# An SSD scan's hand-over to its output projection: a third leading tile, two banks for the norm's spreads, a weight split moved, four state copies reordered

### Which function is being tuned?

```python
def ssd_mixer(h, w_in, conv_w, conv_b, dt_bias, a_log, d_skip, norm_w, w_out):
    ...
    y = ssd_scan(x_ssm, dt, a, bm, cm) + d_skip.astype(f32)[:, None] * x_ssm
    y = y.reshape(b, s, SSD_D_INNER) * jax.nn.silu(z.astype(f32))
    yg = y.reshape(b, s, SSD_GROUPS, SSD_D_INNER // SSD_GROUPS)
    yg = yg * lax.rsqrt(jnp.mean(yg * yg, axis=-1, keepdims=True) + RMS_EPS)
    y = (yg.reshape(b, s, SSD_D_INNER) * norm_w.astype(f32)).astype(h.dtype)
    return y @ w_out
```

### What does the change do?

SSD_OUT leads with three tiles instead of two, and only on the first eight operands: its second panels follow tile by tile. The spreads of the four groups' inverse roots use banks 0 and 1 in turn (with a wait for the earlier group's readers) instead of four banks; tile 2 moves to bank 6. The first spread comes after the scan's last outputs instead of before them, the last one at block 6 instead of 8. In the scan the split of one SSD_OUT panel (the fourth in order) moves from step 12 into the norm's loop (j = 8 on ScalarE, 9 on VectorE). In the first chunk VectorE keeps the state ahead of masking the next weights, and the first reciprocal of step 14 comes after that step's masking. Within the norm's loop the last gating, square, roots and reciprocals move by one or two operands.

```diff
@@ -37,7 +37,7 @@
 
 
 IN_RING = (0, 1, 6, 7, 2, 3)
-OUT_BANKS = {"CONV_OUT": (0, 1, 6, 7, 0, 1, 2, 3), "SSD_OUT": (7, 3, 0, 1, 0, 1, 2, 3)}
+OUT_BANKS = {"CONV_OUT": (0, 1, 6, 7, 0, 1, 2, 3), "SSD_OUT": (7, 3, 6, 1, 0, 1, 2, 3)}
 HELD = 4
 
 
@@ -57,7 +57,7 @@
 
 PHASES = [
     ("NSA_IN", 21, WHOLE, LEAD), ("NSA_OUT", 8, WHOLE, LEAD), ("UP1", 44, WHOLE, LEAD), ("DOWN1", 8, THIRDS, 1),
-    ("SSD_IN", 41, WHOLE, LEAD), ("SSD_OUT", 8, HALVES, 2), ("UP2", 44, WHOLE, LEAD), ("DOWN2", 8, THIRDS, 1),
+    ("SSD_IN", 41, WHOLE, LEAD), ("SSD_OUT", 8, HALVES, LEAD), ("UP2", 44, WHOLE, LEAD), ("DOWN2", 8, THIRDS, 1),
     ("CONV_IN", 24, WHOLE, LEAD), ("CONV_OUT", 8, WHOLE, LEAD), ("UP3", 44, WHOLE, LEAD), ("DOWN3", 8, THIRDS, 1),
 ]
 START, TILES, PARTS, FIRST = {}, {}, {}, {}
@@ -882,22 +882,34 @@
                         mm = block_of(t, p, kb)
                     mm.then_inc(s_pe, 1)
 
-                for p, (off, nb) in enumerate(parts):
-                    for kb in range(nb):
-                        if off + kb < skip or (only is not None and off + kb >= only):
-                            continue
-                        for block_, extra in between:
-                            if block_ == off + kb:
-                                extra()
-                        pe.wait_ge(s_xt, XT[name] + off + kb + 1)
-                        for t in range(head):
-                            if kb == 0:
-                                pe.wait_ge(s_lo, panel(name, t, p) + 1)
-                                if p == 0:
-                                    tile_free(t)
-                            mm = block_of(t, p, kb)
-                            if kb == nb - 1:
-                                mm.then_inc(s_pe, 1)
+                def lead_block(t, p, kb):
+                    if kb == 0:
+                        pe.wait_ge(s_lo, panel(name, t, p) + 1)
+                        if p == 0:
+                            tile_free(t)
+                    mm = block_of(t, p, kb)
+                    if kb == parts[p][1] - 1:
+                        mm.then_inc(s_pe, 1)
+
+                off, nb = parts[0]
+                for kb in range(nb):
+                    if kb < skip or (only is not None and kb >= only):
+                        continue
+                    for block_, extra in between:
+                        if block_ == kb:
+                            extra()
+                    pe.wait_ge(s_xt, XT[name] + kb + 1)
+                    for t in range(head):
+                        lead_block(t, 0, kb)
+                for p in range(1, len(parts)):
+                    off, nb = parts[p]
+                    for t in range(head):
+                        for kb in range(nb):
+                            if off + kb < skip or (only is not None and off + kb >= only):
+                                continue
+                            if t == 0:
+                                pe.wait_ge(s_xt, XT[name] + off + kb + 1)
+                            lead_block(t, p, kb)
                 if only is not None:
                     return
                 held = range(TILES[name] - HELD, TILES[name])
@@ -1235,7 +1247,7 @@
             def spread_group(g):
 
                 for t in range(NT):
-                    mm = pe.matmul(bank[(0, 1, 4, 6)[g]][:, t * P:(t + 1) * P],
+                    mm = pe.matmul(bank[g % 2][:, t * P:(t + 1) * P],
                                    gst[:, 2, 4 * g + t:4 * g + t + 1].to_broadcast([P, P]), ident[:, :],
                                    start=True, stop=True)
                 mm.then_inc(s_gb, 1)
@@ -1243,6 +1255,8 @@
             def spread_ready(g):
 
                 pe.wait_ge(s_gn, g + 1)
+                if g >= 2:
+                    pe.wait_ge(s_hid, KF + 4 * (g - 1))
                 spread_group(g)
 
             def scan_ahead():
@@ -1264,9 +1278,6 @@
                     if G == 2:
                         pe.wait_ge(s_acv, 1)
                     group_sums(G - 2)
-                if G == 4 * NT - 1:
-                    pe.wait_ge(s_xd, 4 * NT)
-                    spread_ready(0)
                 outputs(G)
                 if G == 0:
                     pe.wait_ge(s_ev, EV["UP2"])
@@ -1279,6 +1290,7 @@
                     states(G)
 
             pe.wait_ge(s_xd, 4 * NT)
+            spread_ready(0)
             spread_ready(1)
             group_sums(4 * NT - 2)
 
@@ -1288,7 +1300,7 @@
 
             scan_left = [[(s_stk, 4 * (NT - 1))], [(s_yk, 4 * NT - 1)], [], [], [], [], [(s_yk, 4 * NT)], []]
             project_out("SSD_OUT", yhi, ylo, Q_SSD_POST, scan_left,
-                        between=[(3, step(spread_ready, 2)), (4, last_sums), (8, step(spread_ready, 3))])
+                        between=[(3, step(spread_ready, 2)), (4, last_sums), (6, step(spread_ready, 3))])
             project_in("UP2", Q_F2_PRE, out_banks_left("SSD_OUT"), in_head=tail_norm(Q_SSD_POST, "SSD_OUT"))
 
             def shifted_seam(q, post, out_name, in_name, hi, lo, freed, ada=None):
@@ -1696,8 +1708,6 @@
                     segment_exps(G + 1)
                 if 4 <= G + 1 < 4 * (NT - 1):
                     decay_x(G + 1)
-                if G == 4 * (NT - 1):
-                    weight_hi(st + 40 + SLOTS)
                 if G == 4 * NT - 2:
                     act.activation(small[:, 13:14], small[:, 12:13], ACT.Sqrt)
                     group_roots(0)
@@ -1711,9 +1721,12 @@
             for j in range(NZ):
                 if j == 2:
                     group_roots(2)
+                if j == 4:
                     group_square(4 * NT - 1)
-                if j == 7:
+                if j == 6:
                     group_roots(3)
+                if j == 8:
+                    weight_hi(st + 40 + SLOTS)
                 act.wait_ge(s_hid, KF + j + 1)
                 act.activation(yhi[:, j, :], zb[:, j, :], ACT.Copy).then_inc(s_xh, 1)
             project_out("SSD_OUT", m_x, Q_SSD_POST)
@@ -2368,16 +2381,16 @@
 
             for G in range(4 * NT - 1):
                 c, g = G // 4, G % 4
-                if G == 4 * NT - 2:
-                    inverse_roots(0)
+                if 0 <= G - 1 < 4:
+                    keep_state(G - 1)
                 if 2 <= G + 1 < 4 * NT:
                     weights(G + 1)
-                if 0 <= G - 1 < 4 * (NT - 1):
+                if 4 <= G - 1 < 4 * (NT - 1):
                     keep_state(G - 1)
                 if G == 3:
                     dve.wait_ge(s_cv, 40)
-                if G == 4 * (NT - 1):
-                    weight_lo(st + 40 + SLOTS)
+                if G == 4 * NT - 2:
+                    inverse_roots(0)
                 gated(G)
                 if G + 2 < 4 * NT:
                     x_dt(G + 2)
@@ -2392,13 +2405,16 @@
             for j in range(NZ):
                 g = j // 4
                 if j == 3:
+                    inverse_roots(2)
+                if j == 4:
                     gated(4 * NT - 1)
-                    inverse_roots(2)
+                if j == 8:
+                    inverse_roots(3)
                 if j == 9:
-                    inverse_roots(3)
+                    weight_lo(st + 40 + SLOTS)
                 dve.wait_ge(s_gb, g + 1)
                 dve.scalar_tensor_tensor(out=zb[:, j, :], in0=zb[:, j, :], scalar=col("norm_w", j),
-                                         in1=bank[(0, 1, 4, 6)[g]][:, :], op0=ALU.mult, op1=ALU.mult)\
+                                         in1=bank[g % 2][:, :], op0=ALU.mult, op1=ALU.mult)\
                     .then_inc(s_hid, 1)
                 if j:
                     y_lo(j - 1)
```

### What does the profiler show before the change?

The page is one execution under the profiler, slowest core; times in us unless marked ns, Lnnn a source line. Parts: engine busy times, 40 slices in busy tenths (PEclk is TensorE's granted clock), DMA queues, the critical chain, the costliest instruction groups (busy, mean ns, idle before and its releaser), DMA issues.

```text
span 2123.1 us, 29116 instructions
## 1 busy us (share of the span) xinstructions
PE 2077.5 (98%) x11436; PEld 1724.3 (81%) x11436; DVE 1295.3 (61%) x2288; ACT 867.9 (41%) x1547; POOL 144.2 (7%) x155
## 2 busy tenths in 40 slices
PE   8999999999999999998899999999999999999998
PEld 6877779888888988876789888888988898888887
DVE  5378847877755688637955877766566365333324
ACT  4267754543431354428733544432232244222221
POOL 0000002000000200004602000000110020000001
PEclk9999999999999999999899999999999999999999
DMA  8210002323256333334422333346322223232331
GB/s 273 65 41 21 21 11 84 116 90 100 87 171 216 102 95 107 97 109 152 140 80 70 100 102 97 93 139 235 120 90 90 79 80 100 91 98 90 90 94 64
DMA packets 69592, 217.56 MB, mean 102 GB/s; under 512 B 8016, under 2 KB 11344, under 8 KB 69200
## 3 DMA queue, kind: packets, MB, share of 16 engines
q1 hardware_dynamic: 67440, 209.34, 30.9%
q10 hardware_dynamic: 2016, 6.36, 0.9%
HBM read 212.32 MB, written 2.23 MB: 101 GB/s over the span
## 4 chain that ended last, share of the span: by engine, by line
PE 48%; DVE 2%; ACT 1%; POOL 1%; issue 1%; ACTq 0%; DVEq 0%
PE bank L804 16%; PE bank L808 15%; PE bank L806 15%; POOL h L699 1%; PE bank L749 1%; ACT sqr L1621 0%; PE bank L780 0%; DVE xlo L2433 0%; DVE tmp L2427 0%; PE bank L796 0%; PE bank L1238 0%; PE bank L1231 0%; DVE wlo L1799 0%; DVE tmp L1824 0%; DVE tmp L2547 0%
## 5 line engine op out<-in xcount | busy, mean ns | idle before, releaser
L804 PE MATMUL bank<-xhi,whi 128*128 128x512 f32 (+1 forms) x1848 | 707.3, 383 | 14.4 <-DVE xlo L1813 7.7
L808 PE MATMUL bank<-xhi,wlo 128*128 128x512 f32 (+1 forms) x1848 | 699.5, 378 | 0.0
L806 PE MATMUL bank<-xlo,whi 128*128 128x512 f32 (+1 forms) x1848 | 699.2, 378 | 0.0
L1333 ACT ACTIVATE whi<-raw 128x1024 fp32r<-128x1024 f32 (+1 forms) x321 | 333.4, 1040 | 720.5 <-PE bank L808 695.5
L1799 DVE TENSOR_TENSOR wlo<-raw,whi 128x1024 fp32r<-128x1024 f32 (+1 forms) x321 | 388.0, 1209 | 291.1 <-ACT whi L1333 290.8
L804 PEld LDWEIGHTS bank<-xhi,whi 128*128 128x128 f32 x1848 | 348.3, 188 | 89.8 <-issue 11.9
L808 PEld LDWEIGHTS bank<-xhi,wlo 128*128 128x128 f32 x1848 | 348.2, 188 | 70.0
L806 PEld LDWEIGHTS bank<-xlo,whi 128*128 128x128 f32 x1848 | 348.6, 189 | 67.8
L804 PE MATMUL bank<-hid_hi,whi 128*128 128x512 f32 (+1 forms) x624 | 226.4, 363 | 0.0
L808 PE MATMUL bank<-hid_hi,wlo 128*128 128x512 f32 (+1 forms) x624 | 224.6, 360 | 0.0
L806 PE MATMUL bank<-hid_lo,whi 128*128 128x512 f32 (+1 forms) x624 | 224.6, 360 | 0.0
(11 more groups left out here) (278 smaller groups left out, 2436.3 us busy)
## 6 DMA issues: line engine op xcount, KB each, us to landing
raw<-w SPq DMA_DIRECT2D x297, 512.0 KB, 3.5
ada_w<-w_ada SPq DMA_DIRECT2D x64, 384.0 KB, 4.0
raw<-w SPq DMA_DIRECT2D x24, 384.0 KB, 3.2
row<-cum_rows SPq DMA_DIRECT2D x32, 256.0 KB, 3.6
xbuf<-exp_rows SPq DMA_DIRECT2D x24, 256.0 KB, 3.6
w_k<-w_cmp ACTq DMA_DIRECT2D x1, 2048.0 KB, 11.2
w_v<-w_cmp ACTq DMA_DIRECT2D x1, 2048.0 KB, 7.8
out_t<-h SPq DMA_DIRECT2D x16, 128.0 KB, 1.7
```

Source lines behind the costliest of these rows:

```text
L804: pe.matmul(bk[:, tok], whi[w][:, cols], hi[:, k, tok], start=k == 0, stop=False, skip_group_check=split)
L806: pe.matmul(bk[:, tok], whi[w][:, cols], lo[:, k, tok], start=False, stop=False, skip_group_check=split)
L808: return pe.matmul(bk[:, tok], wlo[w][:, cols], hi[:, k, tok], start=False, stop=last, skip_group_check=split)
L1333: act.activation(whi[g % SLOTS][:, 0:n], raw[g % RAWS][:, 0:n], ACT.Copy).then_inc(s_hi, 1)
```

### How fast was the old version?

| what | before |
|---|---|
| median of 3 runs | 2121.38 us |
| the profiled execution, its time | 2124.82 us |
| its span | 2123.1 us |
| TensorE (PE) busy | 2077.5 us, 98% |
| VectorE (DVE) busy | 1295.3 us, 61% |
| ScalarE (ACT) busy | 867.9 us, 41% |
| GpSimd (POOL) busy | 144.2 us, 7% |
| mean granted TensorE clock | 0.991 |
| the scan, about 968 to 1060 us from the span's start | 92 us |
| the norm's loop on VectorE, first scaling 1055.4 us, last split done 1080.0 us | 24.6 us |

### Faster or slower?

Change in run time: -0.16%.

The changed kernel takes 2120.68 us (median of 21 runs); the kernel before, run beside it, 2123.95 us. The ratio is 0.9984 with a 95% interval of 0.9978 to 0.9990, which is 3.4 us, or 2.1 to 4.7 us. Single runs of either kernel lie up to 8.5 us apart (2117.97 to 2126.43, and 2120.01 to 2128.43), so one profile beside another shows where waits went, and the ratios show what they were worth. The profiled execution took 2119.06 us.

What follows compares the result with a forecast made beforehand. VectorE, nearly always busy, was taken to set the scan's pace. The scan was to end 3 to 3.5 us earlier, less 0.5 us for waits in SSD_OUT: about 3 us, giving 2118.3 us, range 2114.0 to 2122.0.

Steps and rivals of the forecast that it cites:

- The sum: Whole kernel: about 3 us earlier, 2118.3 us; chance 0.36 of faster by over 0.2%, 0.56 of within 0.2%.
- The four copies: First chunk of the scan: VectorE's earlier state copies, about 0.7 us for a filled wait plus 0.8 us for TensorE's release.
- The rest of the change: Split out of the scan 1.21 us, half the reciprocal's 0.90 us wait, less 0.5 us allowed for later waits.
- The failed step: First chunk of the scan: the state copy fills VectorE's 1.51 us wait for the exponentials, worth about 0.7 us.
- half of the 1.66 us wait behind it: First chunk: the earlier copy releases TensorE's state update, shortening VectorE's wait for its outputs; counted at 0.8 us.
- The low clock: First chunk: after waiting 2.41 us TensorE's state update ran at low clock, so VectorE waited 1.66 us for outputs.
- The moved split: One panel's split leaves VectorE's scan for the norm's loop: 1.21 us won in the scan.
- the norm's first reciprocal put behind a masking: End of the scan: the reciprocal behind the next masking hides its wait of 0.90 us, half of it counted.
- The third tile: Start of SSD_OUT: TensorE is already busy all 25.00 us with two tiles, so a third removes no existing idle time.
- the way to the slower side: ScalarE holds the norm's loop, operands come 4 us late, TensorE's clock drops: 2126 us; slower by over 0.2%: chance 0.08.
- The 0.5 us allowed for waits on the last operands and on tile 1's second panel: SSD_OUT's lead: tile 0 may catch up with the norm's loop, tile 1's panel is split late; 0.5 us lost together.

### Why was the prediction right in its sum and wrong in its parts?

The main cause of the 3.4 us is the one reordering that I priced least carefully: VectorE copies each new state of the first chunk ahead of masking the next weights. That alone, on the kernel before, took the time from 2123.67 to 2118.56 us (ratio 0.9975, 0.9966 to 0.9983); everything else without it gave 2124.54 us (1.0001, 0.9992 to 1.0010).

- **The sum**: about 3 us earlier was forecast, 3.4 us measured (interval 2.1 to 4.7). That it came out is luck: two misses of opposite sign met in it. The four copies, counted at 1.5 us, were worth 5.3 us alone (3.6 to 7.2). The rest of the change, counted at 1.2 us (1.21 and 0.45 less 0.5), was worth nothing that shows (from 1.7 us faster to 2.1 slower). The forecast time of 2118.3 us was counted from three runs of the kernel before at 2121.38 us; beside the change that kernel took 2123.95.
- **The failed step: "the state copy fills the wait of 1.51 us for the exponentials, worth the copy's own length of about 0.7 us", and half of the 1.66 us wait behind it.** I took the wait as given, and the copy as filling. It was made by the late copies themselves: TensorE waited 2.28 us for the first copy, turned B late, ScalarE waited 2.81 us for it, and VectorE 1.51 us for ScalarE. With the copies early that wait was not filled but gone, the later wait of 1.66 us too, and the first eight steps took 36.22 us instead of 41.65: 5.4 us where I had counted 1.5. In the four profiles with all copies early (the whole change, the copies alone, two leading tiles, the split put back) the stretch took 36.0 to 37.9 us, in the four with any of them late (the kernel before, the whole change without the copies, the first copy early alone, the third alone) 41.1 to 41.7.
- **A term that the forecast did not have**: VectorE's waits give only 3.1 of these 5.4 us (idle 3.65 us before, 0.60 after). The other 2.4 us are its own instructions, busy 38.00 us before and 35.62 after. One part is seen directly: the maskings of steps 2 and 3 took 2.04 and 2.03 us beside a GpSimd multiply, and 1.56 each once the copy stood there instead. With all copies early VectorE was busy 35.5 to 36.6 us of the stretch. With any of them late it was busy 38.0 to 38.5, but for the third copy alone: there 36.4, with 5.0 us idle.
- **The low clock**: the forecast had TensorE's wait paid again in slow outputs. In the kernel before VectorE did wait 1.66 us for slow outputs, but the clock is the smaller part. With the copies alone the outputs behind the third copy ran as slowly as before (0.70 us for four), and VectorE did not wait for them. With the split put back the first eight steps had the clock of the kernel before, 0.87, and were still 3.7 us shorter; with all copies early the other three profiles show 0.95, with one or more late 0.79 to 0.88.
- **The moved split, counted at 1.21 us, and the norm's first reciprocal put behind a masking, counted at half of its wait of 0.90 us**: the stretch from step 12 to SSD_OUT did shrink, from 26.24 to 24.54 us; in three profiles with the split out of the scan it took 22.6 to 24.5 us, in the five with it there 25.2 to 26.2. But the split lengthened the norm's loop, and with it put back alone the kernel took 2119.67 us (0.9978, 0.9968 to 0.9988), by the median no slower than the whole change. The reciprocal's wait stood in that one profile of the kernel before; three others with the old order of the hand-over (the copies alone, the first alone, the third alone) do not have it. And the first spread's move behind the last outputs had no price in the forecast: in the four profiles with it VectorE waited 1.25 to 2.48 us for that spread, against 1.14 us in the kernel before and none in those three.
- **The third tile, counted as worth nothing**: right. With two tiles again the kernel took 2119.44 us (0.9981, 0.9971 to 0.9991). It also cost something that I had named only as the way to the slower side: ScalarE held the loop 2.42 us for the last group's sums, 0.18 us with two tiles.
- **The 0.5 us allowed for waits on the last operands and on tile 1's second panel, which is split only after the loop**: TensorE waited 0.54 us for the panel and never for operands 8 to 15; SSD_OUT as a whole took 0.95 us more. Of the 4 us that I had named as the way to a slower kernel nothing came, and the clock stayed at 1.00.

What stays open: by the medians the copies alone do better than the whole change (0.9975 against 0.9984), but the intervals overlap, so whether the rest costs up to 2 us or nothing is not settled. The later place of the first spread was not tried by itself. That GpSimd is why VectorE's instructions were longer is read from the traces, not tested by a run. The middle of the scan (steps 8 to 12), which no edit touched, took between 22.0 and 25.3 us in the eight profiles.

### What carries over to other kernels?

When engines feed each other in a ring, a wait that looks like room to fill may be caused, one lap earlier, by the very instruction one wants to put into it: follow it back through every engine before pricing it. Put what another engine waits for ahead of what only the own engine needs, and do it for all steps, since with one early the wait of 2.28 us only moved to the next. And work moved out of a paced stretch is won only if the stretch that takes it in has slack of its own up to the next thing that somebody waits for: here the split, put back, lengthened the scan's last stretch by 1.6 us and shortened SSD_OUT by 0.9.

### What was not expected of the hardware?

One and the same masking on VectorE took twice as long in some steps. Two of them in the kernel after, with GpSimd's nearest instructions (timelines of VectorE and GpSimd):

```profile
960.60 1.29 DVE L2300 TENSOR_TENSOR sqr<-sqr,cbuf 128x512 f32<-128x512 f32 x2
...
967.13 1.04 POOL L721 TENSOR_TENSOR xdec<-xdt,acs 128x512 f32<-128x512 f32 x1 [225.42 <-DVE xdt L2284]
...
1037.84 2.96 POOL L731 TENSOR_TENSOR xbuf<-xbuf,cv 128x512 f32<-128x512 f32 x2 [3.64 <-DMA xbuf<-exp_rows]
1038.54 2.81 DVE L2300 TENSOR_TENSOR ebuf<-ebuf,cbuf 128x512 f32<-128x512 f32 x2
```

The pair took 1.29 us while GpSimd stood idle (the 225 us before 967.13) and 2.81 us beside GpSimd's multiplies. In all eight profiles the pairs of maskings with no GpSimd instruction beside them took 1.28 or 1.29 us, the others 1.29 to 3.10 us. The copies of the state, which read a bank, took 0.68 us beside a multiply (at 972.39 us in the kernel after) and away from one (at 976.32 us in the kernel before). The Trainium skill's page "SBUF — State Buffer" (section "Who interferes with whom") says that a VectorE instruction with two inputs in SBUF contends with a GpSimd instruction that reads SBUF; both do so here, and these lines agree with it. When GpSimd's multiplies run depends on when their rows land from DMA, which is a possible reason, not tested, why the scan's length varies from one execution to the next.

TensorE's clock also did not fall after every wait: in the kernel after, outputs behind a wait of 1.75 us ran at full speed and those behind one of 1.50 us did not. Timeline of TensorE:

```profile
1031.38 1.10 PE L1234 MATMUL bank<-xdec,btok 128*128 128x512 f32 x2 [1.75 <-DVE state L2327]
...
1033.19 0.45 PE L1218 MATMUL bank<-ebuf,xdt 128*64 128x128 f32 x4
...
1044.06 1.36 PE L1243 MATMUL bank<-ones,tmp 128*128 128x1 f32 x8 [1.50 <-ACT tmp L1696]
1045.35 0.70 PE L1218 MATMUL bank<-sqr,xdt 128*64 128x128 f32 x4
```

So the length of one wait does not tell by itself whether the following work will be slow (0.45 against 0.70 us for the same four matmuls), and a forecast should give such a term a range.
